# A mixture-of-experts router fed from h without its norm factor, block by block beside the output projection

## What was changed

Squares of h, transposes, router matmuls and the first expert splits become steps called from inside the output projection (`head_pe`, `head_act`, `head_dve`). The router reads h unscaled, with the gain folded into its weights (`rg`); the norm factor enters the argument of the exponential and the first selection, whose gather reads h itself. The scaled xs is made later, for the second pass on, together with the gate weights (`weights`). The rank matmuls go from five to two ahead of the gather and two behind it. Seven of the first expert loads that wait for no slot are issued first, where five were. Lines that only declare names are left out.

```diff
@@ -790,6 +790,8 @@
                         last.then_inc(S["half_done"], 1)
+                    if layer:
+                        moe.head_pe(pe, j)
...
@@ -1037,6 +1039,8 @@
                     split_hi(2 * (U_OUT + j) + 4)
+                    if layer:
+                        moe.head_act(act, j)
...
@@ -1428,6 +1432,8 @@
                                                    v, ALU.mult, ALU.add), S["f_out_taken"])
+                    if layer:
+                        moe.head_dve(dve, j)
...
@@ -1885,7 +1891,12 @@
                     past = None if first(p) else expert_of(p - 1)
-                    for place in places:
+                    order = list(places)
+                    if first(p):
+                        early = [a for a in order if a >= RING and a - RING in SKIPPED]
+                        order = [a for a in order if a < RING] + early + [
+                            a for a in order if a >= RING and a not in early]
+                    for place in order:
...
@@ -1906,27 +1917,56 @@
             @block.tensor
-            def _(pe):
-                pe.wait_ge(G["dense_cleared"], 1)
-                pe.sem_inc(G["begun_again"], 1)
-                pe.sem_inc(S["scat_psum"], 1)
-                norm_pe(pe, S, xs)
-                pe.wait_ge(S["xraw_ready"], 4)
-
-                r = par_of("router").rearrange("p (k e) -> p k e", k=KD)
-                for t in range(TT):
-                    for k in range(KD):
-                        last = pe.matmul(psum[0][:, 8 * t:8 * t + 8], xraw[:, k, t * P:(t + 1) * P], r[:, k, :],
-                                         start=(k == 0), stop=(k == KD - 1))
-                last.then_inc(S["rt_psum"], 1)
+            def _(pe, out_stage=None):
+                def transposes(b):
+
+                    pe.wait_ge(M["f_out_taken"], b + 1)
+                    if b >= 2:
+                        pe.wait_ge(S["xraw_ready"], b - 1)
+                    for kk in range(2):
+                        for t in range(TT):
+                            last = pe.transpose(psum[2 + b % 2][:, kk * SEQ + t * P:kk * SEQ + (t + 1) * P],
+                                                h[:, t, (2 * b + kk) * P:(2 * b + kk + 1) * P], ident)
+                    last.then_inc(S["xT_psum"], 1)
+
+                def router(b):
+
+                    pe.wait_ge(S["xraw_ready"], b + 1)
+                    pe.wait_ge(S["rg_ready"], 1)
+                    r = rg.rearrange("p (k e) -> p k e", k=KD)
+                    for t in range(TT):
+                        for k in (2 * b, 2 * b + 1):
+                            last = pe.matmul(psum[4][:, 8 * t:8 * t + 8], xraw[:, k, t * P:(t + 1) * P], r[:, k, :],
+                                             start=(k == 0 and t == 0), stop=(k == KD - 1), skip_group_check=True)
+                    if b == 3:
+                        last.then_inc(S["rt_psum"], 1)
+
+                def head(j):
+                    if j == 1:
+                        pe.wait_ge(G["dense_cleared"], 1)
+                        pe.sem_inc(G["begun_again"], 1)
+                        pe.sem_inc(S["scat_psum"], 1)
+                    if j >= 1:
+                        transposes(j - 1)
+                    if j >= 2:
+                        router(j - 2)
+
+                if out_stage is not None:
+                    head(out_stage)
+                    return
+                transposes(3)
+                router(2)
+                router(3)
 
                 pe.wait_ge(S["rt_member"], 1)
                 m = member.rearrange("p (t e) -> p t e", t=TT)
-                pe.matmul(psum[1][:, 0:8], trix, m[:, 0, :], start=True, stop=True)
-                pe.matmul(psum[1][:, 8:16], ones, m[:, 0, :], start=True, stop=False)
-                pe.matmul(psum[1][:, 8:16], trix, m[:, 1, :], start=False, stop=True)
-                pe.matmul(psum[1][:, 16:24], ones, m[:, 0, :], start=True, stop=False)
-                pe.matmul(psum[1][:, 16:24], ones, m[:, 1, :], start=False, stop=True).then_inc(S["rank_psum"], 1)
+                pe.matmul(psum[1][:, 0:16], trix, member, start=True, stop=True, skip_group_check=True)
+                pe.matmul(psum[1][:, 8:16], ones, m[:, 0, :], start=False, stop=True, skip_group_check=True
+                          ).then_inc(S["rank_psum"], 1)
+
+                def counts():
+                    pe.matmul(psum[7][:, 0:8], ones, m[:, 0, :], start=True, stop=False)
+                    pe.matmul(psum[7][:, 0:8], ones, m[:, 1, :], start=False, stop=True).then_inc(S["rank_psum"], 1)
...
@@ -1936,8 +1976,8 @@
                             last = pe.matmul(psum[6 + at // 512][:, at % 512:at % 512 + s],
-                                             xs[:, t, k * P:(k + 1) * P], sel[:, t, 0:s], start=(t == 0),
-                                             stop=(t == TT - 1))
+                                             (h if first(p) else xs)[:, t, k * P:(k + 1) * P], sel[:, t, 0:s],
+                                             start=(t == 0), stop=(t == TT - 1))
...
@@ -2041,6 +2082,8 @@
                             pe.wait_ge(S["selT_ready"], p + 1)
+                            if first(p):
+                                pe.wait_ge(S["xs_ready"], TT)
...
@@ -2078,14 +2121,36 @@
 
-                act.wait_ge(G["dense_cleared"], 1)
-                act.sem_inc(G["begun_again"], 1)
-                for i in W13:
-                    hi(i, 0, 0)
-                norm_act(act, Order(act, S["act_own"]), S, squares,
-                         lambda t: act.wait_ge(M["f_out_taken"], DM // UC))
-                for i in W13:
-                    hi(i, 1, 0)
+                def squares(b):
+                    act.wait_ge(M["f_out_taken"], b + 1)
+                    for t in range(TT):
+                        act.activation(xs[:, t, b * UC:(b + 1) * UC], h[:, t, b * UC:(b + 1) * UC], ACT.Square,
+                                       scale=DM ** -0.5, accum_out=ss[:, 4 * t + b:4 * t + b + 1]
+                                       ).then_inc(S["sumsq_ready"], 1)
+
+                def turned_h(b):
+                    act.wait_ge(S["xT_psum"], b + 1)
+                    act.activation(xraw[:, 2 * b:2 * b + 2, :].rearrange("p k s -> p (k s)"), psum[2 + b % 2][:, :],
+                                   ACT.Copy).then_inc(S["xraw_ready"], 1)
+
+                def head(j):
+                    if j == 1:
+                        act.wait_ge(G["dense_cleared"], 1)
+                        act.sem_inc(G["begun_again"], 1)
+                        squares(0)
+                    if j >= 2:
+                        hi(j - 2, 0, 0)
+                        turned_h(j - 2)
+                        squares(j - 1)
+
+                if out_stage is not None:
+                    head(out_stage)
+                    return
+                turned_h(2)
+                turned_h(3)
+                squares(3)
+                for i, c in ((0, 1), (1, 1)):
+                    hi(i, c, 0)
...
@@ -2175,26 +2240,26 @@
                                    scale=DM ** -0.5, accum_out=ss[:, t:t + 1]).then_inc(S["sumsq_ready"], 1)
-                    act.wait_ge(S["sumsq_ready"], TT + t + 1)
+                    act.wait_ge(S["sumsq_ready"], 4 * TT + t + 1)
 
             @block.gpsimd
             def _(pool):
                 pool.wait_ge(G["dense_cleared"], 1)
                 pool.sem_inc(G["begun_again"], 1)
                 o = Order(pool, S["pool_own"])
-                norm_pool(pool, o, S)
+                pool.wait_ge(S["sumsq_sum"], 1)
+                o.step(pool.tensor_scalar(rtmp[:, 0:TT], ss[:, 8:8 + TT], 1.0, 1e-6, ALU.mult, ALU.add))
+                o.run(pool.tensor_tensor(rstd[:, 0:TT], rtmp[:, 0:TT], con[:, C_HALF:C_HALF + TT], ALU.pow),
+                      S["rstd_ready"])
                 for t in range(TT):
-                    pool.wait_ge(S["sumsq_ready"], TT + t + 1)
+                    pool.wait_ge(S["sumsq_ready"], 4 * TT + t + 1)
                     o.step(pool.tensor_scalar(rtmp[:, t:t + 1], ss[:, t:t + 1], 1.0, 1e-6, ALU.mult, ALU.add))
                     o.run(pool.tensor_tensor(rstd[:, t:t + 1], rtmp[:, t:t + 1], con[:, C_HALF:C_HALF + 1],
                                              ALU.pow), S["rstd_ready"])
 
             @block.vector
-            def _(dve):
+            def _(dve, out_stage=None):
                 o = Order(dve, S["dve_own"])
-                dve.wait_ge(G["dense_cleared"], 1)
-                dve.sem_inc(G["begun_again"], 1)
-                dve.sem_inc(S["scat_taken"], 2)
...
@@ -2206,7 +2271,11 @@
                     for t in range(TT):
-                        ins = dve.tensor_scalar(sel[:, t, 0:s], iota[:, 0:s], col(so, t, p), None, ALU.is_equal)
+                        if first(p):
+                            ins = dve.tensor_scalar(sel[:, t, 0:s], iota[:, 0:s], col(so, t, p), rstd[:, t:t + 1],
+                                                    ALU.is_equal, ALU.mult)
```

(74 more changed lines are left out.)

## The computation

```python
h = h + jnp.sum(gates * y_br, axis=2) @ w_out[l]
xn = rmsnorm(h, norm_ffn[l])          # h * rsqrt(mean(h^2) + 1e-6) * gain
...
def moe_swiglu(x, w_router, w1, w3, w2):
    logits = jnp.einsum('bsd,de->bse', x, w_router).astype(jnp.float32)
    top_v, top_i = lax.top_k(logits, TOP_K)
    top_p = jax.nn.softmax(top_v, axis=-1)
    gates = jnp.sum(jax.nn.one_hot(top_i, N_EXPERTS, dtype=jnp.float32) * top_p[..., None], axis=-2)
    out = jnp.zeros_like(x)
    for e in range(N_EXPERTS):
        out = out + gates[..., e:e + 1].astype(x.dtype) * swiglu(x, w1[e], w3[e], w2[e])
    return out
```

## Where the time went without the edit

| | before |
|---|---|
| median of 3 | 2001.68 us |
| profiled execution, its own time | 2002.8 us |
| its span | 2000.8 us |
| PE / PEld busy | 93% / 87% |
| VectorE (DVE) busy | 78% |
| ScalarE (ACT) busy | 59% |
| GpSimd (POOL) busy | 3% |
| low parts of expert weights, L2252 | 322 x 2286 ns |
| high parts of expert weights, L2079 | 322 x 1910 ns |
| expert loads | 336 of 1 MB, 8.0 us from issue to landing |

### One profiled run, no edit

One profiled execution on the slowest core, in us unless ns is written; L12 is line 12 of the kernel. 1 busy time (PEld: TensorE's weight loads), 2 busy tenths in 40 slices (PEclk: granted clock), 3 DMA queues, 4 the chain that ended last, 5 costly groups with the idle time before them and its releaser, 6 DMA issues. The chain is left out here.

```text
span 2000.8 us, 34973 instructions
## 1 busy us (share of the span) xinstructions
PE 1863.8 (93%) x13630; PEld 1736.2 (87%) x13630; DVE 1551.0 (78%) x1883; ACT 1178.9 (59%) x1404; POOL 53.8 (3%) x38
## 2 busy tenths in 40 slices
PE   7989999979998989998997989999999999999997
PEld 7879989979998889988986879998888898888885
DVE  7875575855556886476665998899899999999996
ACT  4533455434444543345533876678787888787884
POOL 0001100000000000100000000000000000000000
PEclk9999999999999989999996999999999999999999
DMA  6333234555543333333553998989999999999994
GB/s 219 126 116 106 96 138 148 178 201 190 183 171 104 122 129 118 105 117 116 185 211 145 380 377 337 357 336 388 411 399 412 411 410 420 386 422 395 412 395 191
DMA packets 97224, 503.14 MB, mean 251 GB/s; under 512 B 9424, under 2 KB 26064, under 8 KB 49872
## 3 DMA queue, kind: packets, MB, share of 16 engines
q1 hardware_dynamic: 97104, 501.49, 64.6%
HBM read 500.40 MB, written 1.05 MB: 251 GB/s over the span
## 5 line engine op out<-in xcount | busy, mean ns | idle before, releaser
L2252 DVE TENSOR_TENSOR wm_lo<-ring,wm_hi 128x2048 fp32r<-128x2048 f32 x322 | 729.8, 2286 | 4.5 <-ACT wm_hi L2079 3.7
L2079 ACT ACTIVATE wm_hi<-ring 128x2048 fp32r<-128x2048 f32 x322 | 604.9, 1910 | 10.3 <-DMA ring<-moe_units 10.3
L1103 DVE TENSOR_TENSOR w_lo<-raw,w_hi 128x1024 fp32r<-128x1024 f32 x208 | 259.9, 1258 | 132.0 <-ACT w_hi L819 130.4
L1975 PE MATMUL banks_all<-wm_hi,xm 128*128 128x256 f32 x2016 | 292.0, 291 | 22.4 <-DVE xm L2236 22.4
L1975 PEld LDWEIGHTS banks_all<-wm_hi,xm 128*128 128x128 f32 x2016 | 268.1, 195 | 43.6 <-ACT wm_hi L2079 16.4
L819 ACT ACTIVATE w_hi<-raw 128x1024 fp32r<-128x1024 f32 x208 | 217.2, 1055 | 88.5 <-PE banks_all L526 35.4
L1975 PE MATMUL banks_all<-wm_lo,xm 128*128 128x256 f32 x1792 | 258.9, 288 | 11.1 <-DVE wm_lo L2252 10.8
L1975 PEld LDWEIGHTS banks_all<-wm_lo,xm 128*128 128x128 f32 x1792 | 235.3, 195 | 16.3 <-DVE wm_lo L2252 15.5
L526 PE MATMUL banks_all<-x_hi,w_hi 128*128 128x256 f32 x1088 | 162.6, 293 | 5.2 <-ACT w_hi L819 4.6
L526 PE MATMUL banks_all<-x_hi,w_lo 128*128 128x256 f32 x1088 | 155.3, 286 | 8.1 <-DVE w_lo L1103 8.1
L526 PE MATMUL banks_all<-x_lo,w_hi 128*128 128x256 f32 x1088 | 154.4, 285 | 0.6 <-DVE x_lo L410 0.6
(11 more groups left out here) (365 smaller groups left out, 2465.6 us busy)
## 6 DMA issues: line engine op xcount, KB each, us to landing
ring<-moe_units SPq DMA_DIRECT2D x336, 1024.0 KB, 8.0
raw<-mix_units SPq DMA_DIRECT2D x208, 512.0 KB, 3.7
work_c<-dense_units SPq DMA_DIRECT2D x16, 1024.0 KB, 4.8
raw<-dense_units SPq DMA_DIRECT2D x12, 1024.0 KB, 4.8
dcv<-dense_units SPq DMA_DIRECT2D x5, 1024.0 KB, 4.8
h<-x SPq DMA_DIRECT2D x2, 512.0 KB, 3.9
gates<-cdiag SPq DMA_DIRECT2D x2, 512.0 KB, 8.0
out<-xs SPq DMA_DIRECT2D x2, 512.0 KB, 2.7
```

Of the source, the lines that this page charges most:

```text
L1103: o.run(dve.tensor_tensor(w_lo[pair_of(u)][cut], raw[u % MIX_SLOTS][cut], w_hi[pair_of(u)][cut].bitcast(F32), ALU.subtract), S["unit_lo"])
L1975: last = pe.matmul(out, x_st[a][:, k, :], w[b][:, k, :], start=(j == 0 and k == 0), stop=(j == len(products) - 1 and k == KD - 1))
L2079: act.activation(pair_at(p, place)[0], slot_at(place), ACT.Copy).then_inc(S["unit_hi"], 1)
L2252: dve.tensor_tensor(b, slot_at(place), a.bitcast(F32), ALU.subtract).then_inc(S["unit_lo"], 1)
```

## Expected

The prediction took one serial chain between the second output projection and the first expert product to set the time, with TensorE nearly idle. Sum: 2001.7 - 14.0 + 0.3 = 1988.0 us, range 1983.5 to 1992.0 us.

## Timing with the edit

Change in run time: -0.81%.

The changed kernel takes 1985.76 us, the median of 4 runs (1985.34 to 1986.95), against 2001.92 us before: 16.2 us less, a ratio of 0.9919 with a 95% interval of 0.9906 to 0.9931. The profiled execution has a span of 1983.9 us against 2000.8 us.

What follows compares the result with a forecast made beforehand.

Steps and rivals of the forecast that it cites:

- One serial chain sets the time, and the expert stage moves with its start: Between second output projection and first expert product: a 34.9 us serial chain; first product 14 us earlier, everything after moving along.
- The rival, saved time that turns into waits for transfers: Expert stage bound by its transfers, not its start; extra TensorE work in the projection stays: 2003 us; chance of slower 0.03.
- "worth little" for the early loads: First expert loads: bringing two transfers forward was expected to be worth little; no size given.
- The TensorE work inside the projection costs 1.7 us: Eight transposes and four router matmuls inside the projection at the full clock: 1.7 us, so it ends near 1052.
- Logits near 5 us behind the projection's end: Last block's update, transposes, copy and router matmuls after the projection put the logits near 1057 instead of 1069.57 us.
- The norm factor ready near 1060 us: GpSimd's factor, ready near 1060 us, now gates only the selection ahead of the gather.
- The ranking without the weight split: From logits to gather, 6.23 us before: a weight split of 2.29 us leaves; the gather starts near 1062 instead of 1075.80.
- A gather of 7.1 us at the granted clock of 0.50: Gather ahead of the first expert product stays 7.1 us long, as TensorE's clock falls to 0.50 after the projection.
- The gate weights and scalings of h come back behind the first product at 0.3 us: An estimated 3.6 us returns on VectorE behind the first product, where it idled 3.44 us; cost about 0.3 us.

## Looking back

### Why the prediction was right

The kernel was forecast at 1988.0 us (1983.5 to 1992.0) and takes 1985.76 us. The main cause is that the norm factor, and all that waits for it, left the serial chain between the output projection and the first expert product: from the projection's last matmul to the router's logits it was 19.33 us and is 3.50, and the first product comes 15.16 us earlier, counted from the projection's first update of h. The router did not have to run beside the projection for this: with all its transposes and matmuls put back behind the projection, but the factor still off its way, the kernel took 1986.02 us.

How the gain splits is shown in part. With the router behind the projection the logits come 13.58 us earlier than before the change. When TensorE was then made to wait for the factor again, 4.62 us of these were lost (1991.43 against 1986.02 us), not all. That kernel still had three of four blocks of squares and two weight splits inside the projection and scaled nothing. The traces put TensorE's idle time there at 3.08 us against 7.74 before: the squares behind the projection take 0.9 us instead of 2.3, GpSimd's pair of operations 1.0 instead of 3.1, and the scaling, 1.4, is gone. No run took these back one by one.

- **One serial chain sets the time, and the expert stage moves with its start: right.** From the first expert product to the end it is 915.67 us before and 915.05 after. With the gather done twice the first product came 6.83 us later and the rest took 914.89 us.
- **The rival, saved time that turns into waits for transfers: did not happen.** The stage is as long as before. The doubled gather alone could not show this: transfers stood still during it (share 0.00 from 1068 to 1080 us), with no slot free, so the end would have moved in either case. But in the changed kernel VectorE waited 0.2 us in all for the high parts from 1080 us to the end, and ScalarE 9.8 us for transfers, at most 1.0 us at a time. A transfer share of 0.98 (1500 to 1700 us) is no proof of a bound here. With the first loads in their old order the kernel took 1985.65 us, so "worth little" for the early loads held too.
- **The TensorE work inside the projection costs 1.7 us: right, 1.76.** But it buys only 2.25 us: with it behind the projection the logits came 0.49 us later in all. The prediction did not set the two against each other.
- **Logits near 5 us behind the projection's end: the term that was mis-sized.** They come 3.50 us behind it. The last block's update, transposes, copy and router matmuls stand end to end in the forecast; in the trace the third block's transposes and the second's router matmuls fill the update, and the third's router matmuls fill the last copy. The squares, which the forecast did not name here, end at 1054.03 us, before the router does at 1054.35. Of these 1.5 us 1.2 are left at the first product (15.16 us earlier, forecast 14.0), the largest part of the 2.2 us by which the forecast was too high.
- **The norm factor ready near 1060 us: wrong, it is ready at 1055.4.** GpSimd's power takes 0.69 us instead of 2.62, and the squares end at 1054.03; how the forecast came to 1060 it does not say. So the factor gates nothing, not even the selection, which starts at 1058.93. Before the change GpSimd's pair of operations stood beside two of VectorE's weight splits. With one split of 2.28 us put back beside GpSimd's pair of small operations, the pair took 2.16 and 0.69 us instead of 0.19 and 0.69. The stretched one was the first of the pair, beside the split; that the power's 2.62 us before the change came about in the same way is inferred from its end, 0.56 us behind the second split. The Trainium skill, "SBUF — State Buffer", section "SBUF: two separate sides", says that a GpSimd operation that reads SBUF and a VectorE operation with two SBUF inputs share a pair of ports that one of them holds for its whole instruction. The split has two such inputs, and by that rule GpSimd's operation ends with the split or just behind it; the trace agrees (1057.93 against 1057.88 us).
- **The ranking without the weight split: right in size, not in its reason.** From logits to gather it was 6.23 us and is 5.14, and the forecast had 5, for a 2.29 us split that leaves that place. But the split had run beside the five rank matmuls and ended with them, at 1074.69 against 1074.59 us, so by itself it could give back 0.1 us at most. What shortened the chain is that two of the five moved behind the gather and two became one: they took from 1072.29 to 1074.59 us, and the rest now takes from 1057.17 to 1058.19. Both changes were needed, and no run separates them.
- **A gather of 7.1 us at the granted clock of 0.50: right.** It is 7.09 us in both kernels. TensorE had little to do while VectorE ranked, and the clock fell from 1.00 to 0.50 between 1054 and 1058 us.
- **The gate weights and scalings of h come back behind the first product at 0.3 us: wrong, they cost nothing.** The next weight split starts 9.10 us after the first product, where it was 9.16.

What the forecast passed over is the clock in the front of the chain. Before the change TensorE idled for 7.74 us while h was squared and scaled, its granted clock fell to 0.50 (1.2 of 2.4 GHz), and 16 transposes and 32 router matmuls then ran at that level: 11.6 us from the first transpose to the logits. With the router put back straight behind the projection the same work takes 5.75 us from the projection's end to the logits, with 3.70 us of router matmuls instead of 7.00. So the 13.6 us that this kernel gains at the logits are 7.7 us of waiting and 5.8 us of slow and poorly overlapped TensorE work. How much of the 5.8 is the clock alone was not isolated: where TensorE was made to wait for the factor with nothing to do (3.1 us idle), the logits came 4.62 us later, and 3.31 us later when it was kept busy meanwhile. This shows the clock costing 1.31 us after a short idle time; before the change, the router alone lost 3.3 us. The Trainium skill, "TensorE: Matmul & The Clock Gate", section "What's actually happening", names the same two levels and says that idling brings the lower one; the windows agree, with 0.84 from 1052 to 1054 us and 0.50 from 1054 us on, behind a projection that ended at 1050.24.

What stays open: executions differ by up to 1.7 us ahead of the projection's first update of h (1031.96 to 1033.69 us over eight profiled executions), in work that no change here was aimed at. With the gather done twice it is there at layer 0's first update of h already (413.1 us, 411.3 in the changed kernel); with the split beside the power it is not (411.3), and 1.1 us arise between the two. Its cause was not looked for, and it blurs differences of about 1 us between medians; the positions counted from the first update do not have it.

### What to carry to other kernels

A factor that scales all values of a token alike need not stand ahead of a choice that it can't change: send the unscaled values through the choice and put the factor in where the first result needs it. Price such a chain by what its idle engine does next, too: here TensorE began its next work at the granted clock of 0.50 behind 7.74 us of waiting, and behind 3.08. When a chain has two parts side by side that end together, as the rank matmuls and the split did, shortening one gives nothing. A delay that arrives in full at the end does not say what bounds the stage behind it; look whether transfers could run ahead meanwhile. And try the plain form first, since here working block by block beside the projection added 0.49 us to what the reordering had brought.

### What the runs showed of the hardware

- A GpSimd operation on 128x2 elements took 0.19 us where VectorE ran only operations of up to 128x16 elements, and 2.16 us beside a VectorE subtraction of 128x2048 that began 0.17 us earlier; they ended within 0.05 us of each other.
- The granted clock stayed at 0.50 from 1058 to 1069 us before the change, through 16 transposes and 32 router matmuls, and through the 7.09 us gather. In the kernel that waited idle for the factor it was at 1.00 from 1056 to 1058 us, behind twelve of the same transposes and with the first eight router matmuls under way. Why it came back in one and not in the other is open.
- The first group of eight expert matmuls that took 1.2 us or less, and so ran at the full clock, began 3.6 us after the first expert product in the changed kernel, 6.5 us before the change and 4.8 us with the split beside the power. The next weight split began 9.10, 9.16 and 9.09 us after the product all the same, so this decided nothing.
